# A hybrid decoder layer: the convolution part and the q, k, v projection run as one loop

## The diff under test

The loops `*_mix1` and `*_qkv` of TensorE, ScalarE and VectorE become one loop each, `*_front`. Its step k is step s = k - 22 of the projection. The barrier between the two parts is gone; single waits stand in its place. The layer norm's last full group (b = 3) runs six steps later than before and the samples' group (b = 4) seven, in other PSUM banks (4 and 5 in place of 1 and 7). The gates, the scalars and the transpositions of the stored tails move to steps of the joined loop. The weights of k and v are loaded behind the last GLU projection. The barrier between the delta part and the output projection is gone as well, again with single waits in its place; the output projection takes tile 0 first and the sample tile second. Two staging buffers (`otp3` for the first tail of q, k, v, and `otl` at another address) let the evictions of the tails go without a wait for the first tail's store; z begins with a wait for the `otl` stores in place of it, and `act_decay` moves from z to step 52. `ss_in`, `mem_in`, `otp` lie where `Z` was.

```diff
@@ -460,6 +463,8 @@
             pe.wait_ge(*on("act_q", "pres", 0))
         elif 1 <= j < J2:
             pe.wait_ge(*on("dve_n" if j % 2 == 0 else "act_n", "ev", j - 1))
+        elif j in (J2, J2 + 1):
+            pe.wait_ge(*(on("act_d", "ln", NT - 1) if j % 2 else on("act_ds", "ln")))
...
+    def mbank(b):
+        return 1 if b < 3 else 4
+
+    def vbank(b):
+        return 7 if b < 3 else 5
+
     def pe_var(pe, b, c):
         k, n = b * 4 + c, ng(b * 4)
-        if c == 0 and b >= 1:
+        if c == 0 and b in (1, 2, 4):
             pe.wait_ge(*on("dve_ln", "var", b - 1))
+        elif c == 0 and b == 3:
+            pe.wait_ge(*on("dve_u", "u", 19))
         pe.wait_ge(*on("dve_ln", "sq", k))
-        pe.e.matmul(ps[7][:, 0:n], lhsT=onesc[:], rhs=csq[c % 2][:, 0:n], start=(c == 0),
+        pe.e.matmul(ps[vbank(b)][:, 0:n], lhsT=onesc[:], rhs=csq[c % 2][:, 0:n], start=(c == 0),
...
     def ln_unit(k, d):
-        b, c = (k - d) // 4, (k - d) % 4
-        return (b, c) if 0 <= b <= 4 else (None, None)
-
-    K0, K1 = -6, 32
-
-    def pe_mix1(pe):
+        for b in range(5):
+            c = k - d - b * 4 - (0, 0, 0, 6, 7)[b]
+            if 0 <= c < 4:
+                return b, c
+        return None, None
+
+    K0, KQ, NQ = -6, 22, 60
...
+    def pe_front(pe):
         pe.wait_ge(*on("dve_c", "idb"))
-        for k in range(K0, K1):
+        for k in range(K0, KQ + NQ + 2):
+            s = k - KQ
             if 0 <= k <= NT:
...
+            if s == -1:
+                pe_q0(pe, 0)
             if 0 <= k - 6 < 16:
                 pe_conv(pe, k - 6)
+            if 1 <= s < NQ:
+                pe_q0(pe, s)
+            if 0 <= s - 1 < NQ:
+                pe_q1(pe, s - 1)
+            if 0 <= s - 2 < NQ:
+                pe_q2(pe, s - 2)
...
+            if s in (0, 1):
+                pe_ss(pe, s)
+            if s == 2:
+                pe_gates(pe)
+            if s == 13:
+                pe_scalars(pe)
+            if s in (7, 12):
+                norm_transpose(pe, JKV + s // 12, 128)
+            if s in (16, 18):
+                pe_otl(pe, (s - 16) // 2)
+            if s == 41:
+                pe_scalars3(pe)
+                pe_scalars2(pe)
...
+    def act_front(act):
+        for k in range(K0, KQ + NQ + 2):
+            s = k - KQ
...
+            if 0 <= s < NQ:
+                act_q0(act, s)
+            if 0 <= s - 1 < NQ:
+                act_q1(act, s - 1)
+            if s == 42:
+                act_scalars1(act)
+            if s == 52:
+                act_decay(act, 0)
+            if 0 <= s - 2 < NQ:
+                act_q2(act, s - 2)
             b, c = ln_unit(k, 7)
             if b is not None and c == 3:
                 act_ln0(act, b)
...
+    def dve_front(dve):
         dve_consts(dve)
-        for k in range(K0, K1):
+        for k in range(K0, KQ + NQ + 2):
+            s = k - KQ
...
+            if 0 <= s < NQ:
+                dve_q0(dve, s)
+            if 0 <= s - 1 < NQ:
+                dve_q1(dve, s - 1)
+            if 0 <= s - 2 < NQ:
+                dve_q2(dve, s - 2)
             if b is not None and c == 3:
                 dve_ln0(dve, b)
...
+            if s == 2:
+                dve_gates(dve)
+            if s == 3:
+                dve_scalars0(dve)
+            if s == 5:
+                dve_scalars1(dve)
+            if s == 15:
+                dve_scalars2(dve)
+            if s == 40:
+                dve_scalars3(dve)
+            if s == 42:
+                dve_scalars4(dve)
...
         if i >= 2:
             pe.wait_ge(*on("dve_q", "pre", i - 2))
+        elif i == 1:
+            pe.wait_ge(*on("act_ln", "m", 2))
...
+            pe.wait_ge(*on("dve_u", "u", 18))
...
+        if i == 0:
+            dve.wait_ge(*on("ud", 15))
...
     def pool_qkv(pool):
+        pool.wait_ge(*on("pe_u", "ga", 19))
         load_w(pool, wsl[0], w_in, 0, 8, 1536, 512, "w0", ("k",))
         load_w(pool, wsl[1], w_in, 0, 8, 2048, 512, "w1", ("v",))
         pool.wait_ge(*on("pe_q", "mm", 19))
         load_w(pool, wsl[2], w_in, 0, 8, 2560, 512, "w2", ("z",))
...
     def sp_qkv(sp):
+        sp.wait_ge(*on("dve_n", "xn", NT))
         sp.e.dma_start(out=gam[:], in_=pr_d[:, PR_GKV:PR_GKV + 1024]).then_inc(*up16("gam", 1))
+        sp.wait_ge(*on("pe_u", "conv", 14))
+        sp.e.dma_start(out=ss_in[:, :], in_=ssc[:, :]).then_inc(*up16("ssin"))
+        sp.wait_ge(*on("pe_u", "conv", 15))
         sp.e.dma_start(out=mem_in[:], in_=mem[0:128, :]).then_inc(*up16("mem", 0))
-        sp.e.dma_start(out=ss_in[:, :], in_=ssc[:, :]).then_inc(*up16("ssin"))
+        sp_tails(sp)
         sp.e.dma_start(out=nsc_s[:, 0:2, :],
                        in_=ssc.rearrange("(s j) c -> s j c", j=3)[:, 1:3, :]).then_inc(*up16("out"))
         sp.wait_ge(*on("dve_n", "xn", JKV))
         sp.e.dma_start(out=mem_in[:], in_=mem[128:256, :]).then_inc(*up16("mem", 1))
+        sp_otl(sp)
...
     def act_z(act):
-        act_decay(act, 0)
+        act.wait_ge(*on("st_otl", 1))
...
-    OUT = [NT] + list(range(NT))
+    OUT = [0, NT] + list(range(1, NT))
...
     def sp_out(sp):
+        sp.wait_ge(*on("pool_d", "dT", NT - 1))
         sp.e.dma_start(out=gam[:], in_=pr_d[:, PR_GMQ:PR_GMQ + 1024]).then_inc(*up16("gam", 2))
...
     def pool_out(pool):
+        pool.wait_ge(*on("dve_ds", "dT"))
         load3(pool, wq[0][:, :, :], w_mq, 0, 512, "wq0", 0)
...
         pe.wait_ge(*on("wq1", 0))
-        pe.wait_ge(*on("dve_n", "ev", J2))
+        pe.wait_ge(*on("act_n", "ev", J2 + 1))
+        pe.wait_ge(*on("dve_d", "S", NT - 1))
...
+                pe.wait_ge(*(on("pool_d", "dT", t) if t < NT else on("dve_ds", "dT")))
...
     def dve_out(dve):
+        dve.wait_ge(*on("pool_d", "qg", NT - 1))
+        for i in (6, 7):
+            dve.wait_ge(*on("st_mo%d" % (i % 2), i))
+            dve.wait_ge(*on("st_km%d" % (i % 2), i))
...
     def pe_program(e):
         pe = Eng(e, "pe", sems)
-        pe_mix1(pe)
+        pe_front(pe)
+        pe_qkv_tails(pe)
+        pe_z(pe)
         barrier(pe, 0)
-        pe_gates(pe)
-        pe_qkv(pe)
-        pe_z(pe)
-        barrier(pe, 1)
         pe_delta(pe)
-        barrier(pe, 2)
         pe_out(pe)
         pe_attn(pe)
-        barrier(pe, 3)
+        barrier(pe, 1)
         pe_mo(pe)
-        barrier(pe, 4)
+        barrier(pe, 2)
         pe_ffn(pe)
...
     def pool_program(e):
         pool = Eng(e, "pool", sems)
         pool_start(pool)
-        barrier(pool, 0)
         pool_qkv(pool)
         pool.wait_ge(*on("dve_g", "bias"))
         pool.wait_ge(*on("pe_q", "mm", 39))
         pool_D(pool, 0)
         pool_ETs(pool, 0)
-        barrier(pool, 1)
+        barrier(pool, 0)
         pool_wk(pool)
         pool_delta(pool)
-        barrier(pool, 2)
         pool_out(pool)
         pool_b(pool)
         pool_wmo(pool)
-        barrier(pool, 3)
+        barrier(pool, 1)
         pool_probs(pool)
-        barrier(pool, 4)
+        barrier(pool, 2)
         pool_ffn(pool)
...
         sp_start(sp)
         sp_mix1(sp)
+        sp_qkv(sp)
         stored(sp)
         barrier(sp, 0)
-        sp_qkv(sp)
-        stored(sp)
-        barrier(sp, 1)
         sp_delta(sp)
-        stored(sp)
-        barrier(sp, 2)
         sp_out(sp)
...
```

More of the change, by code:

```diff
@@ L253, in program @@
     lnt = [B.t([128, 512], F32, "lnt%d" % i) for i in range(2)]
+    Bo = Alloc(nc, off_zs, None, "bo")
+    otl = Bo.t([32, 512], F32, "otl")
+    otl2 = Bo.t([16, 512], F32, "otl2")
     B = Alloc(nc, A.off, None, "bu")
     upad = B.t([128, 4, 32 + T], BF16, "upad")
+    off_z0 = B.off
     Z = [B.t([128, 4, 540], BF16, "Z%d" % i) for i in range(3)]
+    off_z3 = B.off
     prodc = B.t([128, NS, 31], BF16, "prodc")
@@ L901, in pe_mean @@
         cT_ready(pe, b, 3)
-        if b >= 1:
+        if b == 0:
+            pe.wait_ge(*on("act_u", "cc", 3))
+        elif b != 3:
             pe.wait_ge(*on("act_ln", "m", b - 1))
         else:
-            pe.wait_ge(*on("act_u", "cc", 3))
+            pe.wait_ge(*on("dve_g", "raws"))
         for c in range(4):
-            ins = pe.e.matmul(ps[1][:, 0:n], lhsT=onesc[:], rhs=cT[:, c, b * 512:b * 512 + n], start=(c == 0),
+            ins = pe.e.matmul(ps[mbank(b)][:, 0:n], lhsT=onesc[:], rhs=cT[:, c, b * 512:b * 512 + n], start=(c == 0),
                               stop=(c == 3))
@@ L959, in ln_unit, with pe_otl, act_otl, pe_ss @@
     def ln_unit(k, d):
-        b, c = (k - d) // 4, (k - d) % 4
-        return (b, c) if 0 <= b <= 4 else (None, None)
-    K0, K1 = -6, 32
-    def pe_mix1(pe):
+        for b in range(5):
[4 more added lines that the diff above has]
+    K0, KQ, NQ = -6, 22, 60
+    def pe_otl(pe, i):
+        if i == 0:
+            normed(pe, JKV + 1)
+            for c in range(4):
+                ins = pe.e.transpose(out=ps[6][0:30, c * 128:(c + 1) * 128], in_=utail[:, c, 0:30], identity=ident_f)
+        else:
+            pe.wait_ge(*on("act_ln", "otl", 0))
+            for c in range(4):
```

(124 more changed lines are left out.)

59 lines of the change are left out of this document (26 added, 33 removed).

## What the kernel has to compute

```python
def parallel_mixer(h, conv_buf, sc_buf, s0, w_in, conv_w, conv_b, conv_ln_g, conv_ln_b, sc_w, a_log, dt_bias,
                   dn_norm, w_out):
    bsz, seq, _ = h.shape
    p = h @ w_in
    u = p[..., O_GLU_A:O_GLU_B] * jax.nn.sigmoid(p[..., O_GLU_B:O_QKV])
    c, new_conv_buf = causal_depthwise_conv(u, conv_buf, conv_w)              # width 31, 512 channels
    c = jax.nn.silu(layer_norm(c + conv_b, conv_ln_g, conv_ln_b))
    qkv, new_sc_buf = causal_depthwise_conv(p[..., O_QKV:O_Z], sc_buf, sc_w)  # width 4, 1536 channels
    qkv = jax.nn.silu(qkv).astype(jnp.float32)
    q, k = the l2 norm of each head of q and k; v as it is
    beta, g = sigmoid and decay of the last eight columns of p
    o, s_new = gated_delta_chunked(q, k, v, g, beta, s0.astype(jnp.float32))
    z = p[..., O_Z:O_BETA].reshape(bsz, seq, DN_HEADS, DN_DV).astype(jnp.float32)
    o = rms_norm(o, dn_norm) * jax.nn.silu(z)
    d = o.reshape(bsz, seq, DN_V).astype(h.dtype)
    y = jnp.concatenate([c, d], axis=-1) @ w_out
    return y, new_conv_buf, new_sc_buf, s_new.astype(h.dtype)

def decoder_layer(x, ...):
    y, conv_buf, sc_buf, s = parallel_mixer(rms_norm(x, norm_mix), ...)
    x = x + y
    x = x + memory_attend(rms_norm(x, norm_mem_q), mem_k, mem_v, w_mq, w_mo)
    x = x + swiglu(rms_norm(x, norm_ffn), w_gate, w_up, w_down)
    return x, conv_buf, sc_buf, s
```

## Baseline

| | |
|---|---|
| median of 3 runs | 1418.12 us (1418.03 to 1494.71) |
| profiled execution, its own time | 1409.88 us |
| its span (slowest core; all cores 1392.4 to 1408.0) | 1408.0 us |
| PE busy | 1223.0 us, 87% |
| DVE busy | 669.1 us, 48% |
| ACT busy | 516.4 us, 37% |
| POOL busy | 166.6 us, 12% |

### Profiler output for the unedited kernel

One profiled execution on the slowest core, in us unless ns is written; L12 is line 12 of the kernel. 1 busy time (PEld: TensorE's weight loads), 2 busy tenths in 40 slices (PEclk: granted clock), 3 DMA queues, 4 the chain that ended last, 5 costly groups with the idle time before them and its releaser, 6 DMA issues.

```text
span 1408.0 us, 26595 instructions; the slowest of 8 cores (1392.4 to 1408.0 us)
## 1 busy us (share of the span) xinstructions
PE 1223.0 (87%) x9590; PEld 677.2 (48%) x9590; DVE 669.1 (48%) x1671; ACT 516.4 (37%) x1059; POOL 166.6 (12%) x170
## 2 busy tenths in 40 slices
PE   1888618999878989979989669989999999999997
PEld 1333313454445776844445444445555445555443
DVE  3335444544625666536749766532332223332355
ACT  4445444333335666534458653321111001111222
POOL 1000011100025665410000000001000000000000
PEclk9999858999987778559999889999999999999999
DMA  9864405200035344628267968546936001962022
GB/s 236 161 136 96 102 21 102 31 1 11 27 69 118 82 107 113 107 64 201 76 177 220 196 191 252 165 98 102 145 62 97 1 1 30 149 116 44 16 119 107
DMA packets 120415, 145.99 MB, mean 104 GB/s; under 512 B 14606, under 2 KB 94750, under 8 KB 120255
## 3 DMA queue, kind: packets, MB, share of 16 engines
q1 hardware_dynamic: 69263, 109.67, 28.1%
q0 software_dynamic: 51024, 34.62, 18.2%
HBM read 160.87 MB, written 19.17 MB: 128 GB/s over the span
## 4 chain that ended last, share of the span: by engine, by line
PE 75%; DMA 9%; DVE 7%; issue 4%; ACT 4%; SPq 0%; DVEq 0%; POOL 0%; ACTq 0%; POOLq 0%
PE ps L403 40%; PE ps L2502 12%; PE ps L404 6%; DMA wsl_m<-w_in 3%; PE ps L1107 3%; DMA qb_qb<-q_d 2%; PE ps L834 2%; PE ps L1722 1%; PE ps L466 1%; PE ps L1431 1%; DMA wk_wk<-w_mk 1%; PE ps L2353 1%; PE ps L1441 1%; DVE Kt_at L2285 1%; DMA u_d<-upad_bu 1%
## 5 line engine op out<-in xcount | busy, mean ns | idle before, releaser
L403 PE MATMUL ps<-hT_m,wsl_m 128*128 128x512 bf16 (+1 forms) x840 | 178.9, 353 | 10.1 <-DMA wsl_m<-w_in 6.5
L2484 ACT ACTIVATE sgf_f<-ps 128x416 f32<-128x416 f32 (+1 forms) x110 | 56.7, 515 | 330.1 <-PE ps L404 330.1
L2493 DVE TENSOR_TENSOR aT_f<-ps,sgf_f 128x416 bf16<-128x416 f32 (+1 forms) x110 | 64.7, 588 | 217.5 <-PE ps L404 217.5
L2502 PE MATMUL ps<-wdn_f,aT_f 128*128 128x512 bf16 (+1 forms) x748 | 162.1, 379 | 3.4 <-DVE aT_f L2493 2.1
L403 PE MATMUL ps<-hT_m,wg_f 128*128 128x416 bf16 (+1 forms) x770 | 153.5, 340 | 0.7 <-ACTq L412 0.7
L403 PE MATMUL ps<-hT_m,wu_f 128*128 128x416 bf16 (+1 forms) x770 | 153.4, 339 | 0.0
L2502 PEld LDWEIGHTS ps<-wdn_f,aT_f 128*128 128x128 bf16 (+1 forms) x748 | 71.6, 97 | 93.6 <-issue 8.8
L403 PEld LDWEIGHTS ps<-hT_m,wsl_m 128*128 128x128 bf16 x840 | 72.4, 101 | 87.1 <-issue 25.2
L403 PEld LDWEIGHTS ps<-hT_m,wg_f 128*128 128x128 bf16 x770 | 75.4, 98 | 60.5 <-issue 2.2
L403 PEld LDWEIGHTS ps<-hT_m,wu_f 128*128 128x128 bf16 x770 | 75.7, 98 | 59.9 <-issue 1.4
L2511 DVE TENSOR_TENSOR x_x<-ps,x_x 128x512 f32<-128x512 f32 (+1 forms) x68 | 46.7, 688 | 73.1 <-PE ps L2502 73.1
(11 more groups left out here) (362 smaller groups left out, 2184.3 us busy)
## 6 DMA issues: line engine op xcount, KB each, us to landing
Kt_at<-cmk SPq DMA_DIRECT2D x32, 512.0 KB, 5.6
Vt_as<-cmv SPq DMA_DIRECT2D x32, 512.0 KB, 6.5
Z_bu<-u_d SPq DMA_DIRECT2D x64, 135.0 KB, 3.4
xin_b<-x_p SPq DMA_DIRECT2D x16, 512.0 KB, 9.4
xr_xr<-x_p SPq DMA_DIRECT2D x16, 512.0 KB, 5.9
y_p<-x_x SPq DMA_DIRECT2D x16, 512.0 KB, 2.7
wdn_f<-w_down POOLq DMA_DIRECT2D x4, 1408.0 KB, 20.0
wg_f<-w_gate POOLq DMA_DIRECT2D x10, 512.0 KB, 8.7
```

The source lines that it names most:

```text
L403: pe.e.matmul(out, lhsT=lhs(kc), rhs=rhs(kc), start=(kc == 0), stop=False)
L2484: act.e.activation(out=sgf[q % 3][:, 0:n], in_=ps[2 * (q % 3)][:, 0:n], func=AF.Silu).then_inc(*up("act_f", "sg", q))
L2493: dve.e.tensor_tensor(out=aT[:, f, t0:t0 + n], in0=ps[2 * (q % 3) + 1][:, 0:n], in1=sgf[q % 3][:, 0:n], op=ALU.mult).then_inc(*up("dve_f", ...
L2502: ins = pe.e.matmul(ps[6 + half][:n, :], lhsT=aT[:, k, t * 128:t * 128 + n], rhs=wdn[half][:, k, :], start=(k == 0), stop=(k == 10))
```

## Measured

Change in run time: -1.3%.

The changed kernel takes 1398.99 us (median of 4 runs, 1397.12 to 1403.21) where the kernel before takes 1418.07 us in the same comparison: ratio 0.987, 95% interval 0.9842 to 0.9898. That is faster by 1.3%, about 18 us where 39 were forecast. The profiled execution took 1398.45 us. In some executions of any of these kernels the cores of one die run at a lower granted clock and the time is up to 12% longer; ratios leave these out, and two variants of which only two other executions were made have no ratio.

What follows compares the result with a forecast made beforehand. The prediction took TensorE to bound the kernel wherever it is fed, and summed 37 us at the gap and 3 at the barrier to 40 us off 1418, predicting 1379 us, range 1365 to 1396.

Steps and rivals of the forecast that it cites:

- 49.7 us of that gap can go: Between the last convolution matmul and the first q matmul: letting the projection follow the convolution directly removes 49.7 us.
- 8 to 18 us back, 13 in the middle: First 60 us of projection: norm work moved there, sample units and in-order waits return 8 to 18 us, leaving 37 gained.
- The strongest way to no gain: Joined loop: about 20 projection steps each wait some 2.5 us for a norm's chain, 50 us, time near 1420 us.
- The wait in z: In z: the wait for a store was worth 0 to 1 us.
- The barrier behind the delta part: Behind the delta part: TensorE waits 3.9 us at the barrier; 3 us counted as gain, since residual rows must still land.

## Review

### Why the prediction was wrong

The prediction was 1379 us, in a range of 1365 to 1396, and 1399 was measured: the direction was right and the size twice too large. Its steps:

**"49.7 us of that gap can go": 43.6 of them went.** The gap between the last convolution matmul and the first eviction of a projection shrank from 52.0 to 8.4 us (medians of the cores). The convolution itself ended 4.6 us later: 1.0 stands already at its first matmul, 2.5 at the 14th of its 16 units, and the rest comes with the last unit, where the store ahead of its transfer took 3.7 us in place of 1.8. Every variant shows the late end, and why was not found. So the projection starts 39.0 us earlier.

**"8 to 18 us back, 13 in the middle": this step failed.** By projection step 17, 29.4 of the 39.0 us were lost again. The forecast added up busy times: VectorE would hold 57 us of work in TensorE's 60, so it would keep up; for the waits it added a guess, worked out from no row. But between steps 2 and 17 TensorE was idle 16.8 of 62.8 us (0.8 of 36.1 before), while VectorE was busy only 32.9 and ScalarE 31.2. No engine was full. A projection step passes through TensorE, VectorE, TensorE, ScalarE, VectorE and TensorE again with two buffers, and in the traces each engine keeps the program's order; a norm pass, an Ln and Exp, a table load or a gate that stands in one engine's order ahead of a link of this chain holds the link up. On one core TensorE waited 9.6 us, in four pieces, for VectorE's squares of the late norms; in the longest, 3.44 us went by ahead of a matmul of 0.17 us, with the next projection's matmuls ready behind it.

**The main cause is the two late layer norms riding in projection steps 3 to 16.** With these two norms left out (their tokens go on unnormalised) the delta part started 15.1 us earlier and the kernel took 0.9748 of the time before in place of 0.987. Their cost isn't one wait. Letting no engine wait for another's norm work of the same step made the delta part start 1.1 us earlier (ratio 0.9831); taking away the four table loads by putting Copy for their Ln and Exp, 2.3 (0.9853); both together, 6.6 (0.9807); leaving out only the centring, scaling and SiLU passes, 7.2. With waits and tables gone, 8.5 of the 15.1 us are left. I take them for the passes and sums themselves standing in the way of the chain, but no run shows how they divide between the engines. Nor does one clear the other passengers: with the memory tokens' norm and the gates' scalars moved behind step 16, step 17 came 8.3 us earlier, and all of it was lost again in their new place.

**Work in the gap was not counted as staying.** TensorE had 11.56 us of work in the gap on core 1. The prediction quoted TensorE's busy time there and let the whole gap go. The 144 small matmuls of the gates, 4.0 us, were the largest piece: with them moved ahead of the last convolution unit, where TensorE waits for a transfer anyway, the delta part started 5.2 us earlier (ratio 0.981).

**The clock followed the waits.** In the changed kernel TensorE's clock was granted at 1.2 GHz for 13.7 us between steps 2 and 17, and never in the same steps before. At that level seven 512-column matmuls took 3.15 us, against 1.67 at 2.4 GHz. The forecast let the low clock go with the gap. It also decided what a wait was worth: with the norms' waits opened, TensorE's idle time fell by 3.5 us, but its clock was low for 17.1 us and it was busy 2.0 us longer with the same work; with the table loads gone as well, the clock was low for 10.2 us.

**The strongest way to no gain was half right.** It said that the joined loop runs at the pace of the norms, because VectorE and ScalarE take their instructions in order: 2.5 us a step for 20 steps, near 1420 us. Measured, 29.4 us in 17 steps, 1.7 a step, and half of that went with the norms. That each step waits for a norm's chain did not hold, since opening these waits gave 1.1 us. It should have shaped the middle of the forecast, not its edge.

**The wait in z, "0 to 1 us": 4.9 us.** From the last prompt eviction to the first SiLU of z it took 12.6 us before and 7.7 after, by the medians of the marks. Two things stood there before (ScalarE on core 1 in order of time: start, us, what, idle time before it):

```profile
373.99 1.54 ACT L1291 ACTIVATE otp_q<-ps 16x512 f32<-16x512 f32 x3 [2.02 <-DMA nsc_p<-otp_q]
375.54 1.28 ACT L1585 ACT_TABLE_LOAD   x1
376.84 0.63 ACT L1585 ACTIVATE ETc_d<-Dm_d 128x512 f32<-128x512 f32 x1
377.49 1.28 ACT L1367 ACT_TABLE_LOAD   x1
378.78 1.09 ACT L1367 ACTIVATE zT_m<-ps 128x512 bf16<-128x512 f32 x2
```

The wait for the store that the forecast meant was 2.0 us, on two of the eight cores 3.0 and 3.5. And the change moved the decay's Exp out of z into step 52, which the forecast left out: a table load, the Exp and the load back to SiLU's table, 3.2 us. Of the two, ScalarE now gives 0.9 us back waiting for z's first matmuls. The Trainium skill, page "ScalarE: Activation LUTs", section "Rules for kernel authors", tells the author to group functions by table set and do all of one set before switching. The trace agrees with the load's price: 1.28 us each time, as the page's section "What ACT_TABLE_LOAD costs" has it; that section adds a drain of about 1.38 us to each switch, and no such drain shows here (the load at 377.49 us is followed by its activation at 378.78).

**The barrier behind the delta part, "3 us": it held.** The kernel is 14.3 us ahead when the delta part ends, 16.9 at the third output tile and 18.0 at the last one (medians of the cores). On core 1 the third tile's matmul followed the delta part's last VectorE pass after 12.2 us before and 8.8 after; the 3.9 us barrier wait went, and 2.3 us for the residual rows took its place, whose transfer of 5.41 us is requested only when the delta part is done. By the end of the attention 1.9 us of this were lost again, 0.9 of them ahead of its first scores, and 2.6 more by the end of the span; where, was not followed up.

Put together: 39.0 - 29.4 - 0.2 = 9.4 us from the front where 37 were forecast, 5.6 from z up to the start of the delta part where 0 to 1 were, 3.7 from the barrier where 3 were. The marks show 15.0 us at the delta part, 18.0 at the last output tile, 13.5 at the end of the span; the timed ratio says 18, with an interval of 14 to 22.

### What to carry to other kernels

A sum of busy times below the bounding engine's time doesn't show that work will hide there. Where every step runs through several in-order engines with two buffers, ask how far the inserted work can push one link of that chain, and hold a burst (a table load, Ln, Exp, squares, a table load: 5.1 us on ScalarE in one trace) against the time that a step takes (2.4 us in the kernel before). And before a gap is written off as waiting, list the bounding engine's own work in it: it stays, and can be moved into a wait that nothing else fills.

### What the runs showed that was not expected

- Two removals gave more together than one by one: opening the norms' waits 1.1 us, dropping their table loads 2.3, both 6.6. TensorE's idle time nearly adds up (3.5, 1.8 and 6.6 us less); the rest is its clock, low for 17.1, 13.7 and 10.2 us. The timed ratios don't resolve this.
- Moving the gates' scalars and the memory norm out of the tight steps gave 8.3 us there and cost 10.1 later, on core 1 4.5 us of it in one wait, because TensorE used the scalars in the very step in which VectorE made them, where it had eight steps between before.
- A shift of the norms' sums by one loop step, meant to free TensorE, made the delta part start 4.7 us later in the profiled execution. TensorE was idle as long as without the shift (16.2 and 16.8 us) but its clock was low for 17.1 us in place of 13.7; the timed ratio, 0.988 with an interval of 0.9841 to 0.992, doesn't tell it from the changed kernel.
